# A two-layer decoder trunk on eight cores: norms of the opening in groups, and five edits to the second layer's order

## The chip, the cores and the metric

The kernel runs on the 8 cores of one Trainium2 chip. Each core computes one prompt of 2048 tokens and 16 of the 128 single-token requests; the cores exchange nothing. The metric is the device time of the slowest core, in microseconds (us). In what follows PE is the matrix engine, ACT, DVE and POOL are the scalar, vector and GpSimd engines, and SP issues most of the transfers.

## What is computed

```python
def even_layer(h, ...):                       # layer 0
    q, k, v, g, a_low, hb, gate_b, gate_c, z_b = split(h @ w_in)
    o, s_new = gla_mix(q, k, v, log_a, s0)    # gated linear attention, causal
    o = rmsnorm(o) * silu(g)
    y = gate_b * dwconv3(gate_c * hb) * silu(z_b)
    out = concat([o, y]) @ w_out

def odd_layer(h, buf, ...):                   # layer 1
    a, a_gate, z = split(h @ w_in + b_in, 3)
    u = a * sigmoid(a_gate)
    y = causal_dwconv31(u, buf)
    y = silu(layernorm(y + b_dw)) * silu(z)
    return y @ w_out + b_out

x = x + layer(rmsnorm(x))                     # both layers, then a final rmsnorm
```

## The kernel before

Every engine's program is written out by hand, in order, with semaphores between the engines; there is no scheduler. Matrix products are bf16 with f32 sums in the eight PSUM banks. Three stages follow one another.

**Opening and short convolution (P1).** The 17 tiles of x (16 of 128 tokens, and the 16 single tokens) come in by SP's queue into eight slots, are normed, transposed by PE and written as hT. For each tile t, `n` means: ACT squares the row and sums it (L1104), takes Ln (L1106) and Exp (L1108), which gives the factor, and DVE multiplies the row by it (L1409, counted by the semaphore dve_xn). `x` means: PE transposes the normed tile (L648), and DVE writes it into hT (L1414). `pc.b` means: the projection of channel block c (0 to 7) for token block b (0 to 4), 32 matmuls of PE (L665) in four PSUM banks, of which ACT reads two (L1116, and L1118 with Silu) and DVE the others (L1427 to L1453). A piece c.b can run when the tiles of token block b are in hT; block 0 holds tiles 0 to 3, block 1 tiles 4 to 6, block 2 tiles 7 to 9, block 3 tiles 10 to 12, block 4 the rest. The string P1SEQ gives the order, and PE, ACT and DVE all walk through it, each doing its own share. POOL's queue brings the weights of block c (Wsc). Before that, SP waits for dve_xn 7 ahead of tile 7's load (L403), and POOL waits for dve_xn 5 ahead of the second block's weights.

**Linear attention (P2).** 16 steps of 128 tokens. The change does not touch it.

**Second layer (C).** Steps c = 0 to 8. In step c below 8, PE projects channel block c for five token blocks (`pe_cproj`, L952, 16 matmuls each), ACT takes the sigmoid of the gate (L1337), and DVE writes u (L1680). SP writes u to device memory (`ud`), reads it back in another layout (`X`), and one step later PE runs the convolution of the block (`pe_conv`, L967) with band matrices that POOL builds from the taps (`Wcv`, L612, read from `wtap`). DVE adds the bias and SP writes the result to `yd`. In steps 1 to 4 DVE also computes the taps of the single tokens (`dve_taps_s`, L1705 and L1708), on `scct`, which SP loads in step 0 behind the reads of X. POOL adds the output bias to the residual rows xo 0 to 7 (`pool_row`, L605). After the steps PE runs the z projections (`pe_z`, L999), the layer norm's statistics, and spreads them by a product with a one-hot matrix `row` (`pe_bc`, L1016). Then for each of four blocks b of 512 tokens: DVE applies the norm (`dve_ln`, L1731, L1735), ACT takes Silu (`act_sl`, L1304), POOL multiplies by the gate (L638) into ycT, and PE makes eight half rows cout (`pe_cout`, L1025), which DVE adds to the residual (`dve_add`, L1758). In blocks 2 and 3 the output bias enters by one more matmul per half row (L1023). ACT squares each finished row (L1311), and DVE scales it (`dve_fin`, L1764). The result row q leaves by SP.

The four PSUM banks 0 to 3 are handed out in a ring to z, cout and the small product xq(1), in the order of the list in `rz`.

Of the kernel before, what the change touches and what calls it, by code (L numbers as in the profile page):

```python
# [56 lines left out]
def build_nc():  # L57
# [543 lines left out]
    def pool_row(q):  # L601

        pool.wait_ge(S("bobc_in"), 16)
        pool.wait_ge(*xo_in(q))
        pool.tensor_tensor(out=xo[q], in0=xo[q], in1=bobc, op=ALU.add).then_inc(S("pool_row"), 1)  # L605

    def pool_C():
        pool.wait_ge(S("wtap_in"), 32)
# [20 lines left out]
        for b in range(4):  # L629
            for c in range(8):  # L630
# [1352 lines left out]
```

## Time and profile before

| | |
|---|---|
| median of 3 runs | 1041.49 us (1039.01 to 1043.82) |
| profiled execution, its own time | 1042.38 us |
| its span on the slowest core (core 2) | 1041.3 us |
| spans of the eight cores | 1031.5 to 1041.3 us |
| mean granted clock of PE | 0.953 to 0.959 of full speed |
| PE busy | 913.2 us, 88% |
| DVE, ACT, POOL busy | 536.3, 480.3, 211.0 us |

Busy time is an average over three unlike stages, so it doesn't tell by itself what a change is worth; the stretch that an edit touches does. Times on the trace are microseconds from the start of the span. A clock of 1.00 is 2.4 GHz and 0.50 is 1.2 GHz.

### The profile page before, as it was taken

How to read it: one execution, taken by the hardware profiler on the slowest of the kernel's cores; microseconds unless marked ns; L12 is line 12 of the kernel's file. 1: busy time of each engine (PE TensorE's matmuls, PEld its weight loads, DVE VectorE, ACT ScalarE, POOL GpSimd, SP SyncE). 2: the span in 40 equal slices, each digit the busy share in tenths (PEclk: the TensorE clock that was granted, in tenths of full speed). 3: DMA queues.
4: the chain of work that ended last, by engine and by line, in shares of the span. 5: the costliest groups of instructions: out<-in, count | busy, mean ns of one | idle time of the engine just before them, and what ended most of it. 6: DMA issues, size and time to landing. Idle time of an engine off the chain costs nothing.

```text
span 1041.3 us, 17916 instructions; the slowest of 8 cores (1031.5 to 1041.3 us)
## 1 busy us (share of the span) xinstructions
PE 913.2 (88%) x5711; PEld 484.3 (47%) x5711; DVE 536.3 (52%) x978; ACT 480.3 (46%) x966; POOL 211.0 (20%) x213
## 2 busy tenths in 40 slices
PE   2679799999979899999999999986799999689985
PEld 1345455555534444444444544443455555354422
DVE  3357646556545455555544444442455334167765
ACT  3367622222225556666555544551233435446462
POOL 0200010000011222222000000103476665044330
PEclk9789989999979999999999999998799999989998
DMA  7497059910025444434111111585288663533724
GB/s 186 76 241 130 1 82 170 174 22 1 1 85 118 152 132 140 124 128 136 61 62 42 42 41 42 109 185 142 93 182 190 186 170 107 153 98 122 226 118 184
DMA packets 64455, 121.21 MB, mean 116 GB/s; under 512 B 6751, under 2 KB 41071, under 8 KB 63181
## 3 DMA queue, kind: packets, MB, share of 16 engines
q1 hardware_dynamic: 51213, 75.76, 24.0%
q0 software_dynamic: 13152, 44.31, 21.5%
q8 instruction: 49, 0.80, 0.3%
q14 instruction: 41, 0.34, 0.1%
HBM read 108.90 MB, written 40.57 MB: 144 GB/s over the span
## 4 chain that ended last, share of the span: by engine, by line
PE 71%; ACT 10%; DMA 8%; issue 5%; DVE 4%; SPq 2%; POOL 1%; ACTq 0%; DVEq 0%; POOLq 0%
PE ps L665 22%; PE ps L724 11%; PE ps L952 8%; PE ps L1025 5%; PE ps L800 5%; PE ps L792 5%; PE ps L999 4%; PE ps L967 3%; DMA glas<-sb_s0r 2%; DMA ud<-sb_cc 1%; DMA sb_rr<-x 1%; ACT L1217 1%; ACT sb_xn L1215 1%; DMA sb_cc<-scct 1%; ACT sb_om L1172 1%
## 5 line engine op out<-in xcount | busy, mean ns | idle before, releaser
L665 PE MATMUL ps<-sb_hT,sb_Wsc 128*128 128x416 bf16 (+1 forms) x1280 | 234.7, 347 | 5.5 <-DVE sb_hT L1414 5.5
L665 PEld LDWEIGHTS ps<-sb_hT,sb_Wsc 128*128 128x128 bf16 x1280 | 127.6, 100 | 110.0 <-issue 17.7
L724 PE MATMUL ps<-sb_rr,sb_hT 128*128 128x512 bf16 x768 | 176.0, 384 | 0.0
L952 PE MATMUL ps<-sb_hT,sb_rr 128*128 128x416 bf16 (+1 forms) x640 | 115.7, 343 | 16.5 <-DVE sb_cc L1680 16.5
L724 PEld LDWEIGHTS ps<-sb_rr,sb_hT 128*128 128x128 bf16 x768 | 74.9, 99 | 85.9 <-issue 6.4
L612 POOL TENSOR_TENSOR sb_cc<-sb_cc 128x640 bf16<-128x640 f32 x64 | 79.3, 1274 | 105.3 <-PE ps L967 69.3
L952 PEld LDWEIGHTS ps<-sb_hT,sb_rr 128*128 128x128 bf16 x640 | 62.6, 99 | 67.3 <-issue 20.0
L559 POOL DMA_DIRECT2D sb_s0r<-sgla x32 | 22.6, 708 | 239.7 <-DVE sb_yT L1453 140.8
L1215 ACT ACTIVATE sb_xn<-sb_xt 128x1024 bf16<-128x1024 f32 x16 | 16.9, 1057 | 116.7 <-PE ps L825 98.6
L1337 ACT ACTIVATE sb_cc<-ps,sb_smalls 128x416 f32<-128x416 f32 (+1 forms) x40 | 24.2, 604 | 97.0 <-PE ps L952 97.0
L1680 DVE SCALAR_TENSOR_TENSOR sb_cc<-ps,sb_smalls,sb_cc 128x416 bf16<-128x416 f32 (+1 forms) x40 | 37.9, 948 | 52.2 <-ACT sb_cc L1337 52.0
L1025 PE MATMUL ps<-sb_rr,sb_cc 128*128 128x512 bf16 x256 | 61.5, 394 | 2.6 <-POOL sb_cc L638 2.6
L792 PE MATMUL ps<-sb_Wob,sb_yT 128*128 128x512 bf16 x256 | 61.5, 384 | 0.0
L638 POOL TENSOR_TENSOR sb_cc<-sb_cc 128x512 bf16<-128x512 f32 x32 | 43.0, 1353 | 77.9 <-ACT sb_cc L1304 64.6
L800 PE MATMUL ps<-sb_rr,sb_omTf 128*128 128x512 bf16 x256 | 58.6, 382 | 0.0
L999 PE MATMUL ps<-sb_hT,sb_rr 128*128 128x512 bf16 x256 | 56.9, 382 | 0.0
L1116 ACT COPY sb_rr<-ps 128x416 f32<-128x416 f32 (+1 forms) x40 | 20.1, 503 | 77.4 <-PE ps L665 77.4
L1439 DVE SCALAR_TENSOR_TENSOR sb_tb<-sb_ub,sb_smalls,sb_tb 128x416 f32<-128x416 f32 (+1 forms) x40 | 25.8, 645 | 57.3 <-ACT sb_tb L1120 57.3
L1544 DVE TENSOR_TENSOR sb_xt<-ps,sb_xt 128x512 f32<-128x512 f32 x32 | 22.1, 692 | 62.5 <-PE ps L800 62.5
L1118 ACT ACTIVATE sb_szb<-ps 128x416 f32<-128x416 f32 (+1 forms) x40 | 20.6, 514 | 64.7 <-PE ps L665 64.5
L648 PE MATMUL ps<-sb_identb,sb_rr 128*128 128x128 bf16 (+1 forms) x136 | 13.7, 263 | 37.6 <-DVE sb_rr L1409 37.6
L1514 DVE SCALAR_TENSOR_TENSOR sb_Ut<-sb_Ut,sb_dec,ps 128x256 f32<-128x256 f32 x60 | 26.1, 478 | 33.8 <-PE ps L767 33.8
(242 smaller groups left out, 1378.5 us busy)
## 6 DMA issues: line engine op xcount, KB each, us to landing
sb_rr<-x SPq DMA_DIRECT2D x16, 512.0 KB, 16.6
sb_xt<-x SPq DMA_DIRECT2D x16, 512.0 KB, 3.8
sb_s0r<-sgla POOLq DMA_DIRECT2D x32, 256.0 KB, 3.1
glas<-sb_s0r POOLq DMA_DIRECT2D x32, 256.0 KB, 3.1
x1d<-sb_xt SPq DMA_DIRECT2D x16, 512.0 KB, 2.9
sb_rr<-x1d SPq DMA_DIRECT2D x16, 512.0 KB, 8.3
yd<-sb_cc SPq DMA_DIRECT2D x64, 128.0 KB, 3.6
sb_cc<-yd SPq DMA_DIRECT2D x32, 256.0 KB, 4.3
```

The source lines that it names most:

```text
L612: pool.tensor_tensor(out=Wcv[g % 8].rearrange("k m (p c) -> k (m p) c", p=8), in0=eye16.rearrange("k (o c) -> k o c", o=1).broadcast_to([1 ...
L638: pool.tensor_tensor(out=ycT[b % 2][:, c, :], in0=sl[k % 2], in1=szc[u % 10][:, 512 * (b % 2):512 * (b % 2 + 1)], op=ALU.mult).then_inc(S( ...
L665: mm = pe.matmul(bk(key)[:, :n], Wsc[c % 5][:, g, kc, :], hT[:, kc, 416 * b:416 * b + n], start=(kc == 0), stop=(kc == 7))
L724: mm = pe.matmul(bk((nm, t))[:nt(t), :], hT[:, kc, col0(t):col0(t) + nt(t)], WG[nm][:, kc, :], start=(kc == 0), stop=(kc == 7))
L792: pe.matmul(bk(key)[:], yT[:, c, col0(t):col0(t) + 128], Wob[:, c, n * 512:(n + 1) * 512], start=(c == 0), stop=False)
L800: mm = pe.matmul(bk(key)[:], omTf[:, kc * 128:(kc + 1) * 128], Wot[:, kc, n * 512:(n + 1) * 512], start=False, stop=(kc == 7))
L952: mm = pe.matmul(bk(key)[:, :n], Wab[c][:, kc, g, :], hT[:, kc, 416 * b:416 * b + n], start=(kc == 0), stop=(kc == 7))
L967: mm = pe.matmul(bk(key)[:, 256 * i:256 * (i + 1)], Wcv[g % 8][:, m, :], X[c % 2][:, g % 8, 4 - m:260 - m], start=(m == 0), stop=(m == 4))
L999: mm = pe.matmul(bk(key)[:], Wz[:, c, kc, :], hT[:, kc, 1024 * h + 512 * j:1024 * h + 512 * (j + 1)], start=(kc == 0), stop=(kc == 7))
L1025: mm = pe.matmul(bk(key)[:], ycT[b % 2][:, c, 128 * p:128 * (p + 1)], Woc[:, c, n * 512:(n + 1) * 512], start=(b < 2 and c == 0), stop=(c ...
L1215: act.activation(out=xn1[:], in_=xt[t % 2][:], func=AF.Square, accum_out=ssq1[:, t:t + 1]).then_inc(S("act_ssq1"), 1)
L1680: dve.scalar_tensor_tensor(out=uc[c % 2][:, :, 52 * b:52 * b + np_ // 8], in0=pa[:, :np_].rearrange("k (n p) -> k p n", p=8), scalar=bias, ...
```

## The change

**Opening.** `act_x` takes a range of tiles: it squares all of them, and then takes one Ln and one Exp over their columns. P1SEQ has single norms up to tile 6, then three groups m7.9, m10.12 and m13.16, each written behind a piece; pieces 0.3 and 1.3 move ahead of 2.0 to 2.2. SP no longer waits ahead of tile 7, and POOL loads the second block's weights at dve_xn 3 instead of 5.

**Second layer.** (1) `dve_taps_s` moves from steps 1 to 4 to steps 3 to 6. (2) The one-hot matrix and the first group of y are loaded in step 8, ahead of the last yd writes. (3) The bias of blocks 2 and 3 is added to the residual rows by POOL (`pool_row` 8 to 15) from a second copy of the bias, bobc2, which SP loads into hT's first block; PE's 16 bias matmuls are gone. (4) xq(1) stands behind cout of block 2 on PE and behind four rows on ACT, and DVE's use of it moves into block 3. (5) Row 15 is squared, scaled and written in two halves.

```diff
-P1SEQ = """n0 n1 x0 n2 x1 n3 x2 x3 p0.0 n4 n5 x4 n6 x5 x6 p0.1 n7 p1.0 x7 n8 p1.1 n9 x8 x9 p0.2 n10 p1.2 x10 n11 p2.0 n12 x11 p2.1 x12
-p2.2 p0.3 n13 p1.3 x13 n14 p2.3 x14 n15 x15 n16 x16 p0.4 p1.4 p2.4"""
+P1SEQ = """n0 n1 x0 n2 x1 n3 x2 n4 x3 n5 n6 p0.0 x4 x5 x6 p0.1 m7.9 p1.0 x7 p1.1 m10.12 x8 x9 p0.2 x10 p1.2 x11 x12
+p0.3 m13.16 p1.3 p2.0 x13 p2.1 x14 p2.2 x15 x16 p2.3 p0.4 p1.4 p2.4"""
+    bobc2 = hT[:, 0, 0:TOK].bitcast(F32)
-        elif t == 7:
-            sp.wait_ge(S("dve_xn"), 7)
...
             if c > 0:
+                if c == 8:
+                    sp.wait_ge(S("pool_wcv"), 64)
+                    sp.dma_start(out=row, in_=D["c_row"]).then_inc(S("row_in"), 16)
+                    sp_y(0)
                 sp.wait_ge(*is_read(("cy", 4 * c - 1)))
...
-        sp_y(0)
         sp_y(1)
-        sp.dma_start(out=row, in_=D["c_row"]).then_inc(S("row_in"), 16)
...
+        sp.dma_start(out=bobc2, in_=D["bobc"]).then_inc(S("bobc_in"), 16)
         for p in range(4):
             sp.dma_start(out=xo[12 + p], in_=rows(x1d, 3, p)).then_inc(xo_in(12 + p)[0], 16)
...
-        pool.wait_ge(S("dve_xn"), 5)
+        pool.wait_ge(S("dve_xn"), 3)
...
+                if b == 3 and c % 2:
+                    pool_row(8 + c // 2)
+        for q in range(12, 16):
+            pool_row(q)
...
-        if b >= 2:
-            pe.matmul(bk(key)[:], trib[0:1, :], boutb[:, n * 512:(n + 1) * 512], start=True, stop=False)
...
         pe_cout_b(1)
+        pe_cout_b(2)
         pe_xq(1)
-        pe_cout_b(2)
         pe_cout_b(3)
...
+    def act_x(t0, t1):
+        for t in range(t0, t1 + 1):
...
+            act.activation(out=xn0[t % 6][:n, :], in_=xr[t % 8][:n, :], func=AF.Square, accum_out=ssq0[:n, t:t + 1]).then_inc(S("act_xsq"), 1)
+        act.wait_ge(S("act_xsq"), t1 + 1)
+        act.activation(out=rstd0[:, t0:t1 + 1], in_=ssq0[:, t0:t1 + 1], func=AF.Ln, scale=1.0 / 1024, bias=eps_r[:, 0:1]).then_inc(S("act_xln"), t1 - t0 + 1)
+        act.wait_ge(S("act_xln"), t1 + 1)
+        act.activation(out=rstd0[:, t0:t1 + 1], in_=rstd0[:, t0:t1 + 1], func=AF.Exp, scale=-0.5).then_inc(S("act_xrs"), t1 - t0 + 1)
...
-                if 1 <= c < 5 and b < 2:
-                    dve_taps_s(2 * c - 2 + b)
+                if 3 <= c < 7 and b < 2:
+                    dve_taps_s(2 * c - 6 + b)
...
+            if i == 4:
+                dve.wait_ge(S("act_r2s"), 1)
...
-        for i in range(4):
+        for i in range(3):
             dve_fin(12 + i)
+        dve.wait_ge(S("act_r2"), 10)
+        for n in range(2):
+            half = xo[15][:, 512 * n:512 * (n + 1)]
+            dve.scalar_tensor_tensor(out=half, in0=half, scalar=rstd2[:, 15:16], in1=fgbc[:, 512 * n:512 * (n + 1)], op0=ALU.mult, op1=ALU.mult).then_inc(S("dve_fin"), 1)
```

**What moves in the opening.** This is ACT's program before, from the norm of tile 7 on; L1104 is the square, L1106 the Ln, L1108 the Exp, L1116 to L1120 are ACT's share of a piece.

```order
L1104 ACTIVATE sb_rr,sb_ssq<-sb_rr 128x1024
L1106 ACTIVATE sb_rstd<-sb_ssq,sb_eps_r 128x1
L1108 ACTIVATE sb_rstd<-sb_rstd 128x1
L1116 COPY sb_rr<-ps 128x416
L1118 ACTIVATE sb_szb<-ps 128x416
L1120 ACTIVATE sb_tb<-sb_ub,sb_smalls 128x416
L1104 ACTIVATE sb_rr,sb_ssq<-sb_rr 128x1024
```

This is ACT's program of the changed kernel from the same norm on (L1112 square, L1114 Ln, L1116 Exp, L1124 to L1128 a piece).

```order
L1112 ACTIVATE sb_rr,sb_ssq<-sb_rr 128x1024 x3
L1114 ACTIVATE sb_rstd<-sb_ssq,sb_eps_r 128x3
L1116 ACTIVATE sb_rstd<-sb_rstd 128x3
L1124 COPY sb_rr<-ps 128x416
L1126 ACTIVATE sb_szb<-ps 128x416
L1128 ACTIVATE sb_tb<-sb_ub,sb_smalls 128x416
L1124 COPY sb_rr<-ps 128x416
L1126 ACTIVATE sb_szb<-ps 128x416
L1128 ACTIVATE sb_tb<-sb_ub,sb_smalls 128x416
L1112 ACTIVATE sb_rr,sb_ssq<-sb_rr 128x1024 x3
```

Before, each norm stands alone between pieces (the pattern goes on so), and Silu and Ln alternate at every tile; now three squares, one Ln and one Exp stand together, with two pieces between the groups. The same regrouping stands on DVE, where three scalings (L1427) now stand ahead of a piece and, in the second group, ahead of the writes of tiles 8 and 9 to hT.

**What moves on SP at the end of the convolution.** This is SP's program before; `yd<-sb_cc` is a write of convolved channels, `sb_cc<-yd` a read of them for the norm, `sb_cc<-c_row` the one-hot matrix.

```order
L481 DMA sb_rr<-x1d 128x1024
L485 DMA yd<-sb_cc 16x8x256 x16
L543 DMA sb_cc<-yd 128x4x128 x8
L489 DMA sb_cc<-c_row 128x1024
L492 DMA ccs<-sb_cc 16x1024
L493 DMA ccp<-sb_cc 30x1024
L495 DMA sb_rr<-fgbc 128x1024
```

And of the changed kernel:

```order
L480 DMA sb_rr<-x1d 128x1024
L488 DMA yd<-sb_cc 16x8x256 x8
L484 DMA sb_cc<-c_row 128x1024
L549 DMA sb_cc<-yd 128x4x128 x4
L488 DMA yd<-sb_cc 16x8x256 x8
L549 DMA sb_cc<-yd 128x4x128 x4
L493 DMA ccs<-sb_cc 16x1024
L494 DMA ccp<-sb_cc 30x1024
L496 DMA sb_rr<-fgbc 128x1024
```

The one-hot matrix and four of the reads now stand ahead of the last eight writes.

**What moves on POOL at the end.** Before, the program ends with the eighth row addition and 32 products by the gate:

```order
L605 TENSOR_TENSOR sb_rr<-sb_rr 128x1024
L612 TENSOR_TENSOR sb_cc<-sb_cc 128x640 x8
L605 TENSOR_TENSOR sb_rr<-sb_rr 128x1024
L612 TENSOR_TENSOR sb_cc<-sb_cc 128x640 x8
L605 TENSOR_TENSOR sb_rr<-sb_rr 128x1024 x2
L638 TENSOR_TENSOR sb_cc<-sb_cc 128x512 x32
```

Of the changed kernel the end is this, with L611 the row addition and L643 the product:

```order
L618 TENSOR_TENSOR sb_cc<-sb_cc 128x640 x8
L611 TENSOR_TENSOR sb_rr<-sb_rr 128x1024 x2
L643 TENSOR_TENSOR sb_cc<-sb_cc 128x512 x26
L611 TENSOR_TENSOR sb_rr<-sb_rr,sb_hT 128x1024
L643 TENSOR_TENSOR sb_cc<-sb_cc 128x512 x2
L611 TENSOR_TENSOR sb_rr<-sb_rr,sb_hT 128x1024
L643 TENSOR_TENSOR sb_cc<-sb_cc 128x512 x2
L611 TENSOR_TENSOR sb_rr<-sb_rr,sb_hT 128x1024
L643 TENSOR_TENSOR sb_cc<-sb_cc 128x512 x2
L611 TENSOR_TENSOR sb_rr<-sb_rr,sb_hT 128x1024 x5
```

One row addition stands behind every second product of the last block, and five behind the last one.

## Rows read from the trace of the kernel before

**Rows 1.** PE's waits: line, whom it waited for; us in total, times, longest.
```profile
PE ps L648 <- DVE sb_rr L1409: 37.6, 10, 9.9
PE ps L952 <- DVE sb_cc L1680: 16.5, 2, 15.8
PE ps L1016 <- DMA sb_cc<-c_row: 10.2, 1, 10.2
...
PE ps L1023 <- DVE sb_rr L1758: 4.2, 1, 4.2
```
**Rows 2.** Timeline of PE, opening: start, us, instruction, count [idle before <-releaser].
```profile
44.27 14.32 PE L665 MATMUL ps<-sb_hT,sb_Wsc 128*128 128x416 bf16 x64 [1.59 <-DVE sb_hT L1414]
...
72.38 13.92 PE L665 MATMUL ps<-sb_hT,sb_Wsc 128*128 128x416 bf16 x64 [1.58 <-DVE sb_hT L1414]
...
98.83 17.04 PE L665 MATMUL ps<-sb_hT,sb_Wsc 128*128 128x416 bf16 x96
...
132.04 18.28 PE L665 MATMUL ps<-sb_hT,sb_Wsc 128*128 128x400 bf16 x97 [0.65 <-DVE sb_hT L1414]
```
**Rows 3.** Timelines of ACT and DVE, opening.
```profile
53.88 1.04 ACT L1104 ACTIVATE sb_rr<-sb_rr 128x1024 bf16<-128x1024 f32 x1
...
55.09 1.28 ACT L1106 ACT_TABLE_LOAD   x1
...
35.83 0.59 DVE L1453 TENSOR_TENSOR sb_yT<-sb_tb,sb_szb 128x416 bf16<-128x416 f32 x1 [0.17 <-DVE sb_szb L1448]
...
68.78 0.75 DVE L1409 TENSOR_SCALAR sb_rr<-sb_rr,sb_rstd 128x1024 bf16<-128x1024 f32 x1 [0.33 <-ACT sb_rstd L1108]
...
70.91 1.23 DVE L1414 TENSOR_TENSOR sb_hT<-ps,sb_smalls 128x1024 bf16<-128x1024 bf16 x1 [0.24 <-PE ps L648]
```
**Rows 4.** SP's longest wait in the first 150 us.
```profile
SPq L403 <- DVE sb_rr L1409: 35.1, 1, 35.1
```
**Rows 5.** Around the taps: timelines, a window (PE, PEld, DVE, ACT, POOL, clock, DMA), landings.
```profile
734.73 8.11 PE L952 MATMUL ps<-sb_hT,sb_rr 128*128 128x416 bf16 x32 [15.79 <-DVE sb_cc L1680]
...
732.31 0.66 DVE L1705 TENSOR_TENSOR sb_cc<-sb_cc 128x480 f32<-128x480 f32 x1 [17.16 <-DMA sb_cc<-scct]
...
716.95 3.65 SPq L473 DMA_DIRECT2D sb_cc<-ud  x8
...
735.00:740.00 5.00, 5.00 (x17) 2.24 (x16) 1.67 (x3) 0.00 (x0) 0.00 (x0) 0.53 0.00 0
...
sb_cc<-scct SPq DMA_DIRECT2D x1, 1920.0 KB, 11.0
...
sb_cc<-ud SPq DMA_DIRECT2D x1, 64.0 KB, 4.0
...
ud<-sb_cc SPq DMA_DIRECT2D x1, 512.0 KB, 10.9
```
**Rows 6.** Timeline of PE, from the statistics' spreading to the first output block.
```profile
912.45 3.75 PE L1016 MATMUL ps<-sb_cc 128*128 128x128 f32 x16 [10.19 <-DMA sb_cc<-c_row]
...
928.55 2.03 PE L1016 MATMUL ps<-sb_cc 128*128 128x128 f32 x16
933.15 15.66 PE L1025 MATMUL ps<-sb_rr,sb_cc 128*128 128x512 bf16 x64 [2.57 <-POOL sb_cc L638]
```
**Rows 7.** The last stage: timelines of POOL, DVE and PE, and a row's load.
```profile
874.44 2.35 POOL L605 TENSOR_TENSOR sb_rr<-sb_rr 128x1024 f32<-128x1024 f32 x1
...
988.63 4.95 POOL L638 TENSOR_TENSOR sb_cc<-sb_cc 128x512 bf16<-128x512 f32 x4 [12.32 <-PE ps L1025]
...
958.58 2.24 DVE L1764 SCALAR_TENSOR_TENSOR sb_rr<-sb_rr,sb_rstd 128x1024 f32<-128x1024 f32 x1
...
1030.73 6.06 DVE L1764 SCALAR_TENSOR_TENSOR sb_rr<-sb_rr,sb_rstd 128x1024 f32<-128x1024 f32 x5
...
998.22 0.39 PE L1023 MATMUL ps<-sb_cc,sb_trib 1*128 1x512 bf16 x1
...
sb_rr<-x1d SPq DMA_DIRECT2D x1, 512.0 KB, 11.2
```

More of the change, by code:

```diff
@@ L511, in sp_C @@
         for b in range(1, 4):
-            for p in range(4):
+            for p in range(4 if b < 3 else 3):
                 sp_out(b, p)
@@ L517, in sp_C @@
                     sp.dma_start(out=D["ys"][:, 256 * j:256 * (j + 1)], in_=xos[32 * j:32 * j + NS, :]).then_inc(S("out_ys"), 16)
+        for n in range(2):
+            sp.wait_ge(S("dve_fin"), 16 + n)
+            sp.dma_start(out=rows(D["y"], 3, 3)[:, 512 * n:512 * (n + 1)], in_=xo[15][:, 512 * n:512 * (n + 1)]).then_inc(S("out_last"), 16)
+        for q in range(7, 15):
+            sp.wait_ge(*xo_out(q))
+        sp.wait_ge(S("out_last"), 32)
         sp.wait_ge(S("out_ccs"), 48)
         sp.wait_ge(S("out_ys"), 64)
-        for q in range(4, 16):
-            sp.wait_ge(*xo_out(q))
     def sp_out(b, p):
@@ L537, in sp_y @@
         if L < 2:
-            for i in range(2):
-                sp.wait_ge(S("y_out%d" % i), 128 * 4)
+            sp.wait_ge(S("y_out0"), 128 * 4)
+            sp.wait_ge(S("y_out1"), 128 * (2 + 2 * L))
         else:
@@ L601, in pool_row @@
     def pool_row(q):
-        pool.wait_ge(S("bobc_in"), 16)
+        pool.wait_ge(S("bobc_in"), 16 if q < 8 else 32)
         pool.wait_ge(*xo_in(q))
-        pool.tensor_tensor(out=xo[q], in0=xo[q], in1=bobc, op=ALU.add).then_inc(S("pool_row"), 1)
+        pool.tensor_tensor(out=xo[q], in0=xo[q], in1=bobc if q < 8 else bobc2, op=ALU.add).then_inc(S("pool_row"), 1)
     def pool_C():
@@ L1021, in pe_cout @@
         pe.wait_ge(*is_free(key))
-        if b >= 2:
-            pe.matmul(bk(key)[:], trib[0:1, :], boutb[:, n * 512:(n + 1) * 512], start=True, stop=False)
         for c in range(8):
-            mm = pe.matmul(bk(key)[:], ycT[b % 2][:, c, 128 * p:128 * (p + 1)], Woc[:, c, n * 512:(n + 1) * 512], start=(b < 2 and c == 0), stop=(c == 7))
+            mm = pe.matmul(bk(key)[:], ycT[b % 2][:, c, 128 * p:128 * (p + 1)], Woc[:, c, n * 512:(n + 1) * 512], start=(c == 0), stop=(c == 7))
         mm.then_inc(*fills(key))
@@ L1390, in act_C @@
         act_fin(1, 4, 8)
+        for i in range(4):
+            act_sq(8 + i)
+            act_fin(2 + i, 8 + i, 9 + i)
         act.wait_ge(*is_full(("xq", 1)))
@@ L1465, in dve_P1 @@
         for kind, c, b in p1_steps():
-            if kind == "n":
-                dve_x(c)
+            if kind in "nm":
+                for t in range(c, b + 1):
+                    dve_x(t)
             elif kind == "x":
```

54 lines of the change are left out of this document (25 added, 29 removed).

## The prediction

> **What bounds the kernel now.** I began with the table of cores: all eight lie within 1% of each other at nearly one clock, so one core's trace speaks for all. PE is busy 88% of the span, and in the long middle it never rests, so what can be won is what PE loses elsewhere. The list of PE's waits [rows 1] names it: 37.6 us before the transposes of the opening, 16.5 in the second layer's projections (one wait of 15.8), 10.2 at the one-hot product, 4.2 in the last output blocks. For each I then read the timelines of the engine waited for, and the granted clock beside it, since PE comes out of a long wait at 1.2 GHz: in the slice after the 15.8 us it is 0.53 of full speed [rows 5]. A removed wait gives back that slow stretch too.
>
> **Taps, one-hot matrix.** These two are plain. DVE sits 17.2 us in front of its first tap because scct lands late [rows 5]: SP issues it at about 721 and it takes 11.0. DVE's next u is behind it in its program, PE's next product behind that. From step 3 on scct has long landed. PE keeps its products from 734.73 - 15.79 = 718.9 on; the two pieces left then take 5.7 instead of 8.1, by 17.04 us for three pieces at full clock [rows 2, 5]. Gain 15.8 + 2.4 = 18.2. What comes late next is X: the last of its eight reads is issued at 716.95 + 3.65 - 0.4 = 720.2 and lands 4.0 later, 724.2, while PE wants it at 718.9 + 5.7 = 724.6. Just in time. One step on, the write of u stands behind scct; a write behind such a load took 10.9 [rows 5]. Issued near 727 it lands at 737 to 738, the reads follow 3.6 + 4 later, 745 to 745.5, and PE wants them at 744.6 (four convolutions of 1.5 and five projections of 2.8 later). I book a loss of 0.7: **-17.5**, with bounds of -19 and -13 (the loads of w_z, which POOL now also issues earlier, share the queue).
>
> The one-hot matrix is now issued when POOL has built its last band matrix, which is before its row addition at 874.4 [rows 7]; so it lands some 20 us ahead of need. PE saves the wait of 10.2 and the low clock behind it: 3.75 against 2.03 for the same 16 products [rows 6], and some 0.5 on the z product that follows. The chain behind it, DVE, ACT, POOL and then cout, starts at the end of the same product, so its 2.6 us wait of PE [rows 6] stays. **-12.4**, bounds -13 and -9 (the second group of y still goes behind the last writes; its first use is four tiles into the norm).
>
> **Opening.** Here the parts pull both ways, and I walked the new order by the old durations: a square with its sum 1.2 us, a table load 1.28, a scaling 0.7, a write to hT 1.2 [rows 3], a piece 5.7 at full clock [rows 2].
> - Norms 4 to 6 now come ahead of piece 0.0. DVE ended that piece at 36.4 [rows 3]; norm 4 delays it by 0.6, and three writes to hT follow at once: 37.0 + 3.6 = 40.7, so piece 0.1 starts at 40.9 instead of 44.3: -3.4.
> - 0.1 and 1.0 take 14.3 as before [rows 2], to 55.2. The group m7.9 is behind ACT's share of 0.1 (50.7): three squares 3.5, table load, Ln and Exp 1.9, so tile 7 is scaled at 57.0 and PE waits 2 us. Piece 1.1 ends at 63.8; the lead is 0.9.
> - The group m10.12 is behind ACT's share of 1.1 (64.8, since DVE's u there waits for tile 7's hT): 70.4; three scalings 2.2, hT of 8 and 9 2.4: piece 0.2 starts at 75.1, before 72.4 [rows 2]. Now 2.7 behind. This is the price of grouping: tiles 8 and 9 wait for norms that only block 3 needs.
> - 0.2 and 1.2 with a transpose end at 89.7, 11 and 12 at 90.9, and DVE's share of 1.2 and the hT of 11 and 12 end at 94.5. From there nothing waits: six pieces 34.1 and five transposes 2.2, block 4 at 131.0. Before, it started at 132.04 and ran its first 96 products in 18.3 instead of about 16.5 [rows 2], because PE had idled. So 1.0 + 1.8, less 0.8 for a new slow stretch behind the 3.8 us idle at 91 (none or 1.7): **-2.0**.
> SP's wait of 35 us ahead of tile 7 [rows 4] is gone and the rows come some 20 us earlier, but by this walk no norm waits for a row any more either way, nor a piece for its weights; the loads gain nothing of their own. Bounds: -7 if the engines slip past each other better than I add up, +3 if m13.16 (four squares, 7 us of ACT) holds PE through the PSUM banks.
>
> **The last stage.** PE loses 16 bias products, each some 0.32 between its neighbours (0.39 by the row [rows 7]): 5.1. xq(1) goes behind block 2, so cout(2,0) need not wait for DVE's sixth addition, which was the 4.2 [rows 1]. Against that stands POOL. Its first product of block 3 runs at 988.6 [rows 7], then a second, then row 8, which has to have landed: 979.5 + 11.2 [rows 7] + 1.3 for the bias load ahead of it = 992.0. With 1.24 for each product (4.95 for four) and 2.35 for a row addition [rows 7] the sixth product ends at 1001.8 and the last at 1006.6. ACT's last Silu waits for the sixth, and the factor for rows 4 to 7 is made behind it (Silu 0.8, square 1.3, table load, Ln and Exp 1.9): 1005.9, some 4 us later than now. From 1006 DVE is the bound: 14 additions of 0.6, 11 scalings of 1.2, two halves of 0.65 and the 0.5 of the single tokens, 23.4: 1029.4. Then POOL's remaining five row additions collide with DVE's scalings. When DVE's scaling met a POOL product it took 2.24 instead of 1.28 [rows 7]; six such meetings make +5.4, 1034.8. Before, DVE ended at 1036.8 [rows 7]. The halves give nothing, because row 15's factor was ready before DVE came to it; the smaller last transfer gives at most 0.4. By this row -2.0. If nothing collides PE's own pace is next: its last product at 1025.4, and 6.8 of DVE's work behind, -3.8 to -5. If each scaling waits out a whole row addition, I get 1036.0, -0.8. I take **-1.5**, bounds -6 and +2.
>
> The Trainium skill, SBUF — State Buffer, "SBUF: two separate sides", says that DVE with two SBUF inputs and GpSimd take an exclusive lock for the whole instruction, so the loser blocks fully. It speaks against moving the bias to POOL; by it this term is -0.8 and the sum 32.7 instead of 33.9. The row of 2.24 has the size of waiting out the rest of a 1.27 us product, and so agrees, but no row shows a scaling against a 2.35 us addition.
>
> **Sum.** 17.5 + 12.4 + 2.0 + 1.5 = 33.4. The profiled execution took 1042.38: 1009.0. The median of the three runs is 0.9 lower, 1041.49, which gives **1008**.
>
> **Rivals.**
> - *POOL and DVE block each other fully, or the row additions hold block 3's products more than I add up* (end +2), *together with an opening that gains nothing* (+3): 1014 to 1016. For it: the lock; m10.12 on the way of tiles 8 and 9. Against: the meetings would have to fall at the worst moment each time.
> - *The taps' wait returns as a wait for X.* The margins are 0.4 and -0.9 us; scct, the write of u and w_z now meet within 20 us. If both steps' reads land 4 us late, with a slow clock behind each, the term is -9: 1016. Against: writes of u stood behind large loads before too, as that of 10.9 us, and the long waits of PE name no read of X [rows 1].
> - *The opening gains its whole idle.* PE idles 37.6 us there; if rows and weights, not the order of the norms, held it, removing SP's 35 us wait would give 7 or more: 1003. Against: ACT's order holds the norms behind its shares of the pieces, and 1.28 us of table load stands in each [rows 3].
> - *The edits don't do what they say*: the one-hot wait only turns into one for the second group of y, which lands near 906 and is needed at 910. If it slips by 8 us, -8 instead of -12.4: 1012.5.
> - *Slower than before.* The one thing large enough is PE's clock. PE is at full clock in nearly all of the 700 us of the middle. A stretch at half clock costs half its length; to eat 33 us it would have to last over 66 us where there is none now. Denser work ahead of it could bring that, but nothing in the trace does so: low clock is only seen behind idle. From 67 us on it decides: 1043.
>
> **Chances.** The forecast (1004 to 1012.5) 0.60; the first and fourth rival, 1012.5 to 1018, 0.17; X late, up to 1020, 0.08; opening or end better, below 1004, 0.13; slower 0.01; within 0.5% (5.2 us, about what a measurement of this kernel can tell from no change) 0.01. The range takes in the bounds of the terms: 1000 to 1017.
>
> **What would show it.** PE's wait for DVE in the projections gone, and the two pieces behind it 5.7 us; the one-hot product directly behind z(13), about 2.0 us; piece 0.1 starting near 41 and piece 0.2 near 75 with PE waiting some 10 us ahead of it; block 4 near 131; PE's last output product some 2 to 3 us earlier relative to block 1's end than now; DVE's scalings above 2 us while POOL adds rows. I am wrong if PE waits over 2 us for X in steps 2 or 3, if piece 0.2 starts before 70, or if the end from block 1's last product on is more than 6 us shorter or 2 us longer.

## The result and the profile after

The changed kernel took 1014.85 us in the profiled execution and 1016.68 us in another; its ratio to the kernel before is 0.976 (95% interval 0.973 to 0.979), which on the 1040.94 us of before is 1015.6 us. Two more executions, of 1054.4 and 1116.5 us, in which the cores of one die show a lower granted clock, are left out, as are such executions below. I had forecast 1008 and a range of 1000 to 1017. So the range held it, at its upper end, and the forecast was 8 us too low. The table of cores says at once that something is new: before, all eight spans lay within 10 us; now they are 19 us apart.

```profile
core 0: 1013.8 us, clock 0.965
...
core 2: 997.4 us, clock 0.975
core 3: 1008.1 us, clock 0.965
core 4: 995.0 us, clock 0.973
```

The slowest core is now core 0. Its list of PE's waits, beside [rows 1] (line, whom it waited for; us in total, times, longest):

```profile
PE ps L674 <- DVE sb_hT L1432: 22.9, 4, 10.0
PE ps L657 <- DVE sb_rr L1427: 19.0, 5, 9.6
PE ps L976 <- DMA sb_cc<-ud: 11.4, 1, 11.4
PE ps L1032 <- DVE sb_rr L1775: 9.6, 5, 4.5
```

The waits for u (15.8) and for the one-hot matrix (10.2) are gone. In their place stands one of 11.4 us for X, the reads of ud. The waits for X of cores 0 to 7 add up to 11.4, 6.4, 0, 2.9, 0, 4.7, 4.8 and 7.8 us, and the two cores without one are the fast ones. They do not all stand in one place: on cores 0, 3 and 6 the wait is in step 2, on cores 1 and 7 most of it is in step 4 (5.4 and 6.8 us). Nor is it tied to a core: in the other execution core 2 was the slowest, with 1015.6 us. To see what each edit gave, I cut every core's span at four instructions of PE: the first low-rank product (start of the linear attention), the first projection of the second layer, the last convolution product, and the first output product. The cuts are first and last start times of groups such as these (count, duration ns min/median/max, first and last start), of before on core 2, then of after on core 0 and core 2:

```profile
L967 PE MATMUL ps<-sb_cc x320: 269/273/284, 742.7 to 890.0; 128*128 128x256 bf16 x160
```
```profile
L976 PE MATMUL ps<-sb_cc x320: 269/273/421, 717.7 to 877.0; 128*128 128x256 bf16 x160
...
L976 PE MATMUL ps<-sb_cc x320: 269/273/284, 716.7 to 863.2; 128*128 128x256 bf16 x160
```

| us | opening | attention | steps 0 to 8 | to first output | to the end | span |
|---|---|---|---|---|---|---|
| before, slowest (core 2) | 292.1 | 403.0 | 194.9 | 43.2 | 108.1 | 1041.3 |
| after, slowest (core 0) | 287.8 | 400.7 | 188.5 | 30.5 | 106.3 | 1013.8 |
| after, core 2 | 287.8 | 399.7 | 175.7 | 30.4 | 103.8 | 997.4 |
| before, mean of 8 | 291.8 | 401.9 | 191.9 | 43.2 | 107.6 | 1036.5 |
| after, mean of 8 | 287.4 | 400.3 | 182.1 | 30.4 | 105.6 | 1005.8 |

All columns but one gave what was forecast, or more. By my term, worked out on core 2, the steps should have come to about 177, and they were as short as that only on cores 2 and 4.

**Around X.** PE on core 0 at the start of step 2's convolution, and a window with the clock (us, busy time of PE, PEld, DVE, ACT, POOL, then granted clock, DMA share, GB/s):

```profile
723.56 14.13 PE L961 MATMUL ps<-sb_hT,sb_rr 128*128 128x416 bf16 x80
749.13 2.29 PE L976 MATMUL ps<-sb_cc 128*128 128x256 bf16 x10 [11.44 <-DMA sb_cc<-ud]
...
740.00:745.00 5.00, 0.00 (x0) 0.00 (x0) 0.00 (x0) 0.00 (x0) 0.00 (x0) 0.69 1.02 169
745.00:750.00 5.00, 0.87 (x5) 0.64 (x6) 0.00 (x0) 0.00 (x0) 0.00 (x0) 0.50 1.09 320
```

The projections of step 1 run in 14.13 us, without the old wait. Then PE stands, its clock falls to the lower level (1.2 GHz), and the first ten convolution products take 2.29 us instead of 1.26. In the window the DMA engines are full. What fills them is seen in the landing times (issues, KB each, us from issue to landing): on core 0 the first and last of the eight X reads, issued from 729.11 to 733.60, and the first and last of the eight parts of w_z, issued by POOL from 728.95 to 732.66.

```profile
sb_cc<-ud SPq DMA_DIRECT2D x1, 64.0 KB, 4.3
sb_cc<-ud SPq DMA_DIRECT2D x1, 64.0 KB, 15.1
sb_rr<-w_z POOLq DMA_DIRECT2D x1, 256.0 KB, 5.8
sb_rr<-w_z POOLq DMA_DIRECT2D x1, 256.0 KB, 16.4
```

On core 2, w_z is issued at 727.94, but SP issues the X reads from 725.31 on, 3.8 us earlier than core 0, and only the last of them is late, at 5.8 us. That decides 11.4 us against none. Most of the 3.8 us comes from the write of u ahead of the reads, which SP issues behind scct: at 720.00 on core 0, at 718.99 on core 2.

```profile
ud<-sb_cc SPq DMA_DIRECT2D x1, 512.0 KB, 9.1
ud<-sb_cc SPq DMA_DIRECT2D x1, 512.0 KB, 6.2
```

The wait of step 4 has the same shape. On core 1 the first seven X reads land 2.4 to 2.8 us after their issue; then POOL issues w_oc at 768.20, and the eighth read, issued 0.3 us behind it, takes 13.3.

**Opening.** PE's timeline on core 0, as in [rows 2]:

```profile
39.94 14.19 PE L674 MATMUL ps<-sb_hT,sb_Wsc 128*128 128x416 bf16 x64 [6.09 <-DVE sb_hT L1432]
...
71.67 8.07 PE L674 MATMUL ps<-sb_hT,sb_Wsc 128*128 128x416 bf16 x32 [10.02 <-DVE sb_hT L1432]
...
91.18 19.80 PE L674 MATMUL ps<-sb_hT,sb_Wsc 128*128 128x416 bf16 x96 [4.48 <-DVE sb_hT L1432]
...
123.79 26.44 PE L674 MATMUL ps<-sb_hT,sb_Wsc 128*128 128x416 bf16 x153
```

**One-hot product and the end.** PE, then POOL and DVE, as in [rows 6, 7]:

```profile
889.08 1.95 PE L1025 MATMUL ps<-sb_cc 128*128 128x128 f32 x16
...
907.54 13.76 PE L1032 MATMUL ps<-sb_rr,sb_cc 128*128 128x512 bf16 x62 [2.68 <-POOL sb_cc L643]
...
965.84 2.36 POOL L611 TENSOR_TENSOR sb_rr<-sb_rr,sb_hT 128x1024 f32<-128x1024 f32 x1 [1.62 <-DMA sb_rr<-x1d]
...
980.14 16.55 POOL L611 TENSOR_TENSOR sb_rr<-sb_rr,sb_hT 128x1024 f32<-128x1024 f32 x5
...
982.39 2.17 DVE L1781 SCALAR_TENSOR_TENSOR sb_rr<-sb_rr,sb_rstd 128x1024 f32<-128x1024 f32 x1
```

The one-hot product has no wait ahead of it. At the end POOL's additions take 3.3 us each (16.55 for five) instead of 2.36, and DVE's scalings 2.17 instead of 1.27: the two slow each other.

### The profile page after: what moved, and what is told of

Same layout as the page of the kernel before. It is cut to its first block, busy times and chain, and to the rows that moved or that the text cites. A ratio compares the mean times of both kernels' runs of the same rounds, so it can differ in the third digit from the quotient of the medians.

```text
span 1013.8 us, 17809 instructions; the slowest of 8 cores (995.0 to 1013.8 us)
## 1 busy us (share of the span) xinstructions
PE 893.2 (88%) x5635; PEld 480.5 (47%) x5695; DVE 538.5 (53%) x980; ACT 459.1 (45%) x941; POOL 234.6 (23%) x220
## 4 chain that ended last, share of the span: by engine, by line
PE 68%; ACT 11%; DVE 7%; issue 6%; DMA 5%; SPq 1%; POOL 1%; ACTq 0%; DVEq 0%; POOLq 0%; another core or an unknown queue 0%
PE ps L674 21%; PE ps L733 12%; PE ps L961 9%; PE ps L809 5%; PE ps L801 5%; PE ps L1008 3%; PE ps L976 3%; PE ps L1032 2%; DMA sb_cc<-ud 1%; DMA sb_rr<-x 1%; ACT sb_om L1180 1%; ACT L1225 1%; DVE sb_hT L1432 1%; ACT sb_xn L1223 1%; DMA sb_rr<-x1d 1%
## 5 line engine op out<-in xcount | busy, mean ns | idle before, releaser
L733 PE MATMUL ps<-sb_rr,sb_hT 128*128 128x512 bf16 x747 | 173.9, 384 | 1.3 <-issue 0.3
L961 PE MATMUL ps<-sb_hT,sb_rr 128*128 128x416 bf16 (+1 forms) x640 | 113.0, 338 | 0.7 <-DVE sb_cc L1700 0.7
L1032 PE MATMUL ps<-sb_rr,sb_cc 128*128 128x512 bf16 x250 | 58.7, 392 | 12.7 <-DVE sb_rr L1775 9.6
L643 POOL TENSOR_TENSOR sb_cc<-sb_cc 128x512 bf16<-128x512 f32 x32 | 43.0, 1352 | 62.2 <-ACT sb_cc L1312 50.0
L1124 ACT COPY sb_rr<-ps 128x416 f32<-128x416 f32 (+1 forms) x40 | 20.1, 502 | 81.4 <-PE ps L674 81.4
L976 PE MATMUL ps<-sb_cc 128*128 128x256 bf16 x320 | 41.4, 279 | 11.4 <-DMA sb_cc<-ud 11.4
L1032 PEld LDWEIGHTS ps<-sb_rr,sb_cc 128*128 128x128 bf16 x256 | 25.2, 100 | 45.3 <-issue 18.6
```

What stands on the lines that cost most here:

```text
L733: mm = pe.matmul(bk((nm, t))[:nt(t), :], hT[:, kc, col0(t):col0(t) + nt(t)], WG[nm][:, kc, :], start=(kc == 0), stop=(kc == 7))
L961: mm = pe.matmul(bk(key)[:, :n], Wab[c][:, kc, g, :], hT[:, kc, 416 * b:416 * b + n], start=(kc == 0), stop=(kc == 7))
L976: mm = pe.matmul(bk(key)[:, 256 * i:256 * (i + 1)], Wcv[g % 8][:, m, :], X[c % 2][:, g % 8, 4 - m:260 - m], start=(m == 0), stop=(m == 4))
L1032: mm = pe.matmul(bk(key)[:], ycT[b % 2][:, c, 128 * p:128 * (p + 1)], Woc[:, c, n * 512:(n + 1) * 512], start=(c == 0), stop=(c == 7))
```

## The experiments

All of them edit the changed kernel. The columns of the tables are those above.

**The loads of step 0.** scct in four parts, each behind the X reads of one of the steps 1 to 4:

```diff
-                    sp.dma_start(out=scct, in_=D["scct"]).then_inc(S("scct_in"), 16)
...
+                if 1 <= c < 5:
+                    sp.dma_start(out=scct[:, 2 * c - 2:2 * c], in_=D["scct"][:, 2 * c - 2:2 * c]).then_inc(S("scct_in%d" % (c % 2)), 16)
...
```

> The changed kernel (1015 to 1017 us) with the 2 MB of scct read no longer in one piece in step 0 of the second layer, ahead of the second u's write and reads, but two channel groups at a time (0.5 MB) behind the X reads of steps 1 to 4; first use stays in step 3. Theory A (the scct load stands in the DMA engines ahead of the second u and its X, and the slowest cores wait for it at the start of step 2): PE's wait for X falls from 11.4 us on the slowest core to under 2 on every core, the spans draw together near those of cores 2 and 4 now (995 to 998), and the time is 996 to 1001 us, 15 to 20 under the changed kernel. Theory B (the w_z load by GpSimd's queue, issued at 729 us between the X reads, is what holds them): the wait stays at 8 us or more on the slowest core and the time is within 4 us of the changed kernel. Theory C (the cores' memory traffic simply collides in some cores whatever is loaded): the wait wanders to other steps or cores, time 1008 to 1016.

Measured: ratio to before 0.977 (0.969 to 0.985), slowest core 1011.6. No theory fits as it stood. The wait of step 2 is gone on all cores, as A says: the write of u ahead of its X reads now takes 2.6 to 2.9 us (6.2 to 9.1 in the changed kernel), and the reads are issued before w_z. But cores 1, 3, 4 and 6 now wait 7.0 to 8.5 us in step 4. (Cores 2 and 7 are long for another reason, 116.5 and 117.4 us in the last stage, of which more below.) On core 6, PE, then an X read issued just before 770.73 us, w_oc, which POOL issues at that moment, and an X read issued just after it:

```profile
787.55 2.29 PE L977 MATMUL ps<-sb_cc 128*128 128x256 bf16 x10 [8.24 <-DMA sb_cc<-ud]
...
sb_cc<-ud SPq DMA_DIRECT2D x1, 64.0 KB, 3.3
...
sb_rr<-w_oc POOLq DMA_DIRECT2D x1, 2048.0 KB, 15.9
...
sb_cc<-ud SPq DMA_DIRECT2D x1, 64.0 KB, 15.7
```

The reads ahead of the big load take 3.3 us, those behind it 15.7. This is the same picture as with w_z, one load later. It gave a new theory, D: an X read that enters the DMA queues behind the 2 MB (as written) of w_z or w_oc is some 10 to 12 us late, and 1 to 3 us of difference between cores decides which reads those are.

**w_z later**, the eight loads of w_z behind POOL's 24th weight product instead of its 16th:

```diff
-            if g == 15:
+            if g == 23:
```

> The changed kernel (1015 to 1017 us) with only the w_z load moved, from behind GpSimd's 16th weight product to behind its 24th, one step of the second layer later. Theory A (scct is what delays X of step 1): the X reads are still issued near 729 us on core 0, but land without the 4 MB of w_z beside them: the wait for X falls from 11.4 us by 3 to 5 at most, time 1010 to 1014 us. Theory B (w_z is what holds them): the wait for X falls under 2 us on every core, time 996 to 1001 us. Should w_z come to lie beside the next step's u and X, a new wait of a few us would stand in step 3.

Measured: 0.978 (0.976 to 0.980), slowest core 1015.7. Theory B has the place right, but not the time: the wait in step 2 is gone, though scct still stands where it did and the write of u takes 5.6 to 11.1 us, but cores 0, 1, 2, 4 and 6 wait 7.9 to 11.8 us for X in step 4. On core 0 w_oc is issued at 762.90, behind the first X read (2.7 us), and the other seven take 12.9 to 13.2. On core 4 w_oc is issued at 767.6, and the write of u, which takes 12.5 us from 759.0 on, lets the X reads start only at 771.6. Moving one burst only lets the next one hit. Together with e1 this says what the wait in step 2 needs: a late write of u and w_z beside the reads. It goes when either scct or w_z is moved. Five cores also wait 2.9 us for u in step 3: there a tap product of DVE, 0.65 us by itself, stands 5.0 us beside POOL's issues of w_z and a row addition. That comes back in e5.

**Taps early:**

```diff
-                if 3 <= c < 7 and b < 2:
-                    dve_taps_s(2 * c - 6 + b)
+                if 1 <= c < 5 and b < 2:
+                    dve_taps_s(2 * c - 2 + b)
```

> The changed kernel (1015 to 1017 us) with only the taps of the last token on VectorE put back into steps 1 to 4 of the second layer, so that they wait for scct as before. By the prediction's own term the wait of 12.5 us and the slow clock behind it return: +17 to +19 us on a core that has no wait for X now (cores 2 and 4: 995 to 997 go to 1013 to 1016). If the wait for X that core 0 shows now (11.4 us) is the same lateness in another place, it vanishes as the taps' wait comes back, so core 0 rises by only 5 to 8 us from 1013.8: time 1019 to 1024 us, with all eight spans within 8 us of one another. Rival: the wait for X is caused by something else (the rest of the change) and stays: both waits add, time 1028 to 1034.

Measured: 0.992 (0.987 to 0.997). That ratio is no measure of the edit: in the profiled execution (1038.62 us) cores 6 and 7 come to the first low-rank product only at 308 us, the others at 285 to 288, and the granted clock of core 6 is 0.76 from 60 to 120 us and 0.81 in the 60 us behind it (core 0: 0.86 and 1.00). The other six have spans of 1008.5 to 1018.9. Cores 2 and 4 rise to 1013.9 and 1014.0, as expected, and core 0 by only 2.3, to 1016.1. On the six, PE waits for u 10.9 to 14.5 us again, and for X at most 1.6. The steps take 191.2 on the mean of those six cores, as before the change (191.9). So the waits don't add. In the kernel before, the reads of X were safe from w_z: on core 2 (SP's and POOL's issues)

```profile
747.67 5.16 SPq L473 DMA_DIRECT2D sb_cc<-ud  x8
...
753.93 4.31 POOL L619 DMA_DIRECT2D sb_rr<-w_z  x8
```

the last read is issued by 752.8 and the burst begins 1.1 us later. Without the wait for scct this order is gone. What the taps' move is worth depends on what comes next: 9.8 us here on the mean, 16.2 with nothing in its way (191.9 against 175.7).

**Opening as before** (old order, norms row by row, both old waits):

> The changed kernel (1015 to 1017 us) with the opening alone as before: the old order, norms row by row, and the old waits of SP and GpSimd ahead of the eighth x row and of the second weight load. The first layer then should start its later work where it did before (first low-rank product near 291 to 292 us on cores 0 and 2, 287.8 in the changed kernel): +3 to +4.5 us on every core, time 1018 to 1021 us. Prediction's term: +2. Rival: the opening's gain is lost before the end, since the wait for X that the slowest core has takes it up: 1014 to 1017 us, no difference.

Measured: 0.980 (0.978 to 0.983), slowest core 1017.0. The first low-rank product comes at 291.3 on the mean of the cores, against 287.4: the opening alone gives 3.9 us. The steps take 178.0 on the mean against 182.1, as fewer cores wait for X here, so in this one execution the mean of the spans is only 1.4 us longer. The times of all four executions, 1018.0 to 1022.4 against 1014.9 and 1016.7, say that the opening's gain isn't lost on the way, but not to the microsecond.

**w_z and w_oc in pieces:**

```diff
-                for c in range(8):
-                    pool.dma_start(out=Wz[:, c], in_=D["w_z"][c]).then_inc(S("wz_in"), 16)
...
-                pool.dma_start(out=Woc, in_=D["w_oc"]).then_inc(S("woc_in"), 16)
+            if g >= 15 and g % 3 == 0:
+                i = (g - 15) // 3
+                if i < 8:
+                    pool.dma_start(out=Wz[:, i], in_=D["w_z"][i]).then_inc(S("wz_in"), 16)
+                elif i < 16:
+                    pool.dma_start(out=Woc[:, i - 8], in_=D["w_oc"][:, i - 8]).then_inc(S("woc_in"), 16)
```

> The changed kernel (1015 to 1017 us) with the loads of w_z and w_oc (each 2 MB written to SBUF) no longer in one burst each, behind GpSimd's 16th and 32nd weight product, but in eight pieces each, one behind every third weight product from the 16th on. Theory D (formed on the runs so far: an X read that enters the DMA queues behind such a burst lands 12 to 16 us after its issue instead of 2.5, and whether it does is decided by 1 to 3 us of difference between the cores): PE waits for X under 2 us on every core, the eight spans lie within 5 us of one another, time 996 to 1001 us. Theory A (scct, which still stands in front of the second u here, is what matters): core 0's kind of wait stays at 5 us or more, time 1005 to 1014. Theory C (traffic of other cores): waits of 5 us or more stay somewhere, time over 1008. A core on which VectorE stands 13 us behind GpSimd's row additions (seen on 3 of 40 cores so far) would add 10 us to that core's span.

Measured: 0.976 (0.973 to 0.979), slowest core 1014.5; no faster, but for another reason. No wait for X is longer than 1.1 us any more, though scct still stands where it did and the write of u still takes 6.2 to 11.2 us: that part of theory D holds, and A and C fall. In its place every core waits three times for u, 2.6 to 3.2 us each. On core 3, PE, DVE and POOL:

```profile
752.16 5.68 PE L964 MATMUL ps<-sb_hT,sb_rr 128*128 128x416 bf16 x32 [2.57 <-DVE sb_cc L1703]
...
745.78 4.62 DVE L1728 TENSOR_TENSOR sb_cc<-sb_cc 128x480 f32<-128x480 f32 x1
750.50 0.65 DVE L1731 TENSOR_REDUCE sb_cc<-sb_cc 128x16 f32<-128x480 f32 x1
...
745.07 2.50 POOL L618 TENSOR_TENSOR sb_cc<-sb_cc 128x640 bf16<-128x640 f32 x2
747.53 2.34 POOL L611 TENSOR_TENSOR sb_rr<-sb_rr 128x1024 f32<-128x1024 f32 x1
```

The first tap product of DVE, 0.65 us by itself, stands until 750.4, when POOL's two products and its row addition are over (749.9). Two issues of 0.6 us between POOL's products had pushed its work 1.2 us later in the step, onto the taps. In the changed kernel the tap products take 1.1 us at most on cores 0, 2 and 4; on the other five, all with a wait for X, the longest takes 1.4 to 3.2, so a weaker form of the collision was there already.

**Taps behind POOL's work**, on top of that:

```diff
-                if 3 <= c < 7 and b < 2:
-                    dve_taps_s(2 * c - 6 + b)
+                if 3 <= c < 7 and 2 <= b < 4:
+                    dve_taps_s(2 * c - 8 + b)
```

> The kernel with w_z and w_oc in pieces (e5, 1016 us) with the two taps of each of steps 3 to 6 moved from behind the first and second part of u to behind the third and fourth, where GpSimd's weight products of that step are over. Theory L (in e5 a product of VectorE with two operands in SBUF stood 4.6 to 5.2 us instead of 0.65 while GpSimd's products ran back to back beside it, and PE waited 2.6 to 3.2 us for u in steps 3, 5 and 6): no such product over 1.2 us, PE's waits for u under 1 us, and, with the waits for X gone as in e5, all spans at 996 to 1002 and the time 996 to 1003. Rival: the pieces of w_z and w_oc themselves slow the step (GpSimd's or the memory's side), the waits for u stay and the time is 1012 to 1017.

Measured: 0.963 (0.960 to 0.966), all spans between 994.5 and 1000.9. The tap product takes 0.65 us, no wait of PE for u or X over 0.7 us is left in the steps, and these take 175.7 or 175.8 us on each of the eight cores. On core 3:

```profile
752.44 0.65 DVE L1728 TENSOR_TENSOR sb_cc<-sb_cc 128x480 f32<-128x480 f32 x1
```

This settles the steps. The 12.8 us that core 0 lost there (188.5 against 175.7) are 11.4 of waiting behind w_z and 1.4 of slow clock. On these cores the slow stretch did not grow with the wait: core 3, which waited only 2.95 us, lost another 2.8 in it (its first three groups of ten convolution products took 2.29, 2.31 and 1.78 us instead of 1.26).

**Opening in another order:**

```diff
-n0 n1 x0 n2 x1 n3 x2 n4 x3 n5 n6 p0.0 x4 x5 x6 p0.1 m7.9 p1.0 x7 p1.1 m10.12 x8 x9 p0.2 x10 p1.2 x11 x12
-p0.3 m13.16 p1.3 p2.0 x13 p2.1 x14 p2.2 x15 x16 p2.3 p0.4 p1.4 p2.4
+n0 n1 x0 n2 x1 n3 x2 n4 x3 n5 n6 p0.0 x4 x5 x6 p0.1 m7.9 p1.0 x7 x8 x9 p1.1 m10.12 p0.2 x10 x11 x12 p1.2
+m13.16 p0.3 p1.3 p2.0 x13 p2.1 x14 p2.2 x15 x16 p2.3 p0.4 p1.4 p2.4
```

> The changed kernel (1015 to 1017 us) with only the opening's order changed: the transposes and hT writes of tiles 8 and 9 go ahead of piece 1.1 and so ahead of the norms of 10 to 12; those of 11 and 12 ahead of piece 1.2; the norms of 13 to 16 ahead of piece 0.3. If PE's waits of 10.0 us ahead of piece 0.2 and 4.5 us ahead of piece 0.3 come from hT writes queued behind grouped norms, piece 0.2 starts at 63 to 66 us instead of 71.7 and the first low-rank product at 276 to 281 us instead of 286 to 288. Rival: the rows or weights arrive no sooner, PE then waits for a load instead, and the first low-rank product stays above 284. The time itself: the cores without a wait for X gain all of it (985 to 990), the slowest keeps its wait: 1003 to 1011 us.

Measured: 0.967 (0.961 to 0.973). PE on core 0:

```profile
62.78 5.79 PE L674 MATMUL ps<-sb_hT,sb_Wsc 128*128 128x416 bf16 x32 [1.18 <-DVE sb_hT L1432]
```

Piece 0.2 starts at 62.8 instead of 71.7, at full clock, and the first low-rank product at 272.7 on the mean instead of 287.4: 14.7 us, beyond what I expected, since the slow stretches behind the waits go too. The edit moves three things at once (tiles 8 and 9, tiles 11 and 12, the norms of 13 to 16), and no run tells them apart; piece 0.2 alone comes 8.9 us earlier. The cores without a wait for X end at 981.2 to 982.4. The slowest, core 6 with 1007.0, waits 5.7 us for X, but is the slowest for a reason of the last stage. DVE and POOL there:

```profile
961.30 13.31 DVE L1781 SCALAR_TENSOR_TENSOR sb_rr<-sb_rr,sb_rstd 128x1024 f32<-128x1024 f32 x1 [5.06 <-ACT sb_rstd L1326]
...
962.02 11.51 POOL L611 TENSOR_TENSOR sb_rr<-sb_rr,sb_hT 128x1024 f32<-128x1024 f32 x5
```

One scaling of 1.27 us stands through a block product and five row additions of POOL, and ends behind the last of them. PE waits for the banks; on this core the last stage takes 118.6 us instead of some 104 to 107. It is seen on 4 of the 72 core traces (nine kernels) with the row additions on POOL: here, on two cores of e1 and on one of e4. On the other 68 the two engines alternate, as on core 0 above.

**Bias back on TensorE** for blocks 2 and 3, its row read into hT's place; the halves and xq(1) stay as changed:

```diff
+        if b >= 2:
+            pe.matmul(bk(key)[:], trib[0:1, :], boutb[:, n * 512:(n + 1) * 512], start=True, stop=False)
...
-                if b == 3 and c % 2:
-                    pool_row(8 + c // 2)
-        for q in range(12, 16):
-            pool_row(q)
```

> The changed kernel (1015 to 1017 us) with only the output bias of the third and fourth block back on TensorE (16 products of one row, about 0.38 us each, so about 6 us of PE in a stage where it waits 2.3 and 4.5 us) and no row additions on GpSimd there; the last row in halves stays. By the prediction's term (2.0 us gained by the bias on GpSimd) the stretch from GpSimd's first product of block 3 to the end, 52.1 us in the changed kernel, becomes 54. By the rule of a full lock between VectorE and GpSimd it becomes 52.9. If the sixteen products fit wholly into PE's waits it stays at 52 or falls to 50, as VectorE's scalings go back from 2.0 to 1.27 us. In each case VectorE's scaling of 13.3 us behind five row additions, seen on 3 of 40 cores, cannot happen. Time 1013 to 1018 us, as the wait for X is untouched.

Measured: 0.973 (0.969 to 0.976), slowest core 1012.3 with its wait for X as expected. From the first output product to the end it is 102.9 to 103.9 us (mean 103.6) against 103.7 to 107.5 (mean 105.6) in the changed kernel: 2.0 us better without POOL, though PE has 16 products more. The stretch that my three figures were for, 52.1 us on core 0 of the changed kernel, is 48.4 here: only the last of the three had that sign, and none the size.

**Everything together.** First pieces, scct apart and the order of e6, but taps still in their place:

> Three edits on the changed kernel: w_z and w_oc in pieces, scct in four pieces over steps 1 to 4, and the opening in the new order. If the wait for X is gone on all cores and the opening gains 7 to 10 us, all spans lie at 986 to 992 and the time is 987 to 993 us. If only the opening gains: 1003 to 1011. If neither: 1012 to 1017.

Measured: 0.963 (0.959 to 0.968), spans 994.6 to 1001.2. The opening's gain is there (272.6), but the steps take 187.4, since the taps meet POOL as in e5 (4.6 and 5.2 us). So it is the case in which only the opening gains, at its lower edge: 1002.5 to 1003.4 us. Then with the taps behind POOL's work and the bias on TensorE:

> All mends on the changed kernel together: w_z and w_oc in pieces, scct in four pieces, taps behind the third and fourth part, the opening in the order of e6, bias of the third and fourth block on TensorE. First low-rank product near 272 us, no wait for X or u over 1.5 us, first output product at 873 to 877 us and 103.8 us from there to the end, as on each core of e7: spans 976 to 982 on all cores, time 977 to 984 us. If theory L is wrong: 990 to 1000.

Measured: 985.8 us median, 0.947 (0.945 to 0.949), spans 980.9 to 984.1: opening 272.9, attention 399.6, steps 175.8, 30.4, end 103.8. The waits are gone as expected, but the whole lies some 2 us above what I had expected (spans to 982, time to 984), since the first output product comes at 878.7 and not by 877. And with the norms of tiles 7 to 9 ahead of piece 0.1:

> As e10, with the norms of tiles 7 to 9 put ahead of piece 0.1 instead of behind it in the order of ScalarE and VectorE. PE stood 6.1 us for piece 0.1's hT and 0.4 and 1.2 us for the tiles behind it; if the norms fit into ScalarE's idle time there, piece 0.2 starts 1 to 2 us sooner: time 1 to 2 us under e10. If they delay the reading of piece 0.1's banks instead, PE waits inside pieces 0.1 and 1.0 and it is 0 to 3 us over e10.

Measured: 982.5 us median, 0.943 (0.941 to 0.945), spans 976.6 to 981.8, opening 270.2 on the mean: 3.3 us under e10, where 1 to 2 were expected. This is the best version: 5.7% under the kernel before and 33 us under the changed one.

## Why the prediction was off by 8 us

The sum had four terms. Against them, from slowest core to slowest core:

| term | forecast | slowest core | mean of 8 |
|---|---|---|---|
| taps (steps 0 to 8) | -17.5 | -6.4 | -9.8 |
| one-hot matrix | -12.4 | -12.7 | -12.8 |
| opening (with attention) | -2.0 | -6.6 | -6.1 |
| last stage | -1.5 | -1.8 | -2.0 |
| sum | -33.4 | -27.5 | -30.7 |

**Taps: this is the step that failed**, at "I book a loss of 0.7". That the wait of 15.8 and the slow clock behind it would go was right: on core 2 the steps take 175.7 instead of 194.9, 19.2 us less, where I had 18.2 ahead of that loss (16.2 on the mean of the cores, whose old waits were 12.6 to 16.4). The chain up to the reads was right too. The second layer starts 6.6 us earlier on core 0 than it did on core 2 before, so my 727 for the second write of u becomes 720.4 (it was 720.0), and my 744.6 for PE's need of X becomes 738.0 (it was 737.7). I gave the write 10.9 us, and it took 9.1. But I timed X by scct and u's write alone, and wrote in brackets that w_z "shares the queue" without giving it a time. POOL's issue moved with the steps to 729 us, right among the X reads, and the last of them landed 15.1 us after its issue, not 4.0. My own sign of being wrong, a wait of over 2 us for X in steps 2 or 3, came on cores 0, 3, 5 and 6. The second rival had the place (a wait for X), the size (1016) and the slow clock, and I gave it 0.08. It named scct, the write of u and w_z, but let each read come only 4 us late. scct by itself is not enough, as with w_z and w_oc in pieces nobody waits; it has its share in step 2, where it delays u's write into w_z's burst (e1), and none in step 4, where the burst is w_oc.

That the range held the time was in part luck. The term fell out of its own bounds (-13 at the least, -6.4 on the slowest core), and the opening's extra 4.6 us made up for most of that; without them the time would be near 1020, outside the range. The first rival's band, 1014 to 1016, holds the time as well, but its opening that gains nothing did not come. The metric made the miss worse. The time is the slowest core's, and a margin of under 1 us is no margin on eight cores which differ by 1 to 3 us at that point.

**One-hot matrix: right**, in size and in every check. PE has no wait for the second group of y.

**Opening: right in mechanism, too small.** Undone alone it is worth 3.9, not 2.0; the other 1.7 to 2.3 of its row are in the attention's column, which differs by 6 us between cores of one run, and stay open. Piece 0.1 started at 39.9 (forecast 40.9), and PE waited 10.0 ahead of piece 0.2 (forecast some 10), but that piece started at 71.7, not 75.1. I had let PE wait 2 us for tile 7's transpose and put ACT's share of piece 1.1 at 64.8; the wait was 0.4, and the squares of m10.12 began at 61.8. The price that I named for the grouping, tiles 8 and 9 behind norms that only block 3 needs, was real: taking it away, with the same for tiles 11 and 12 and for the last norms, gave 14.7 us (e6). So the opening held 19 us in all (291.8 to 272.7), over nine times my term.

**Last stage: right in the sum, wrong in its parts.** I took the bias on POOL for a gain. It is a loss of 2.0, and the halves with xq(1)'s new place give 4.0 together (107.6 before, 103.6 in e7); no run tells these two apart. The row of 2.24 that I went by was repeated (scalings of 2.17 beside POOL), and POOL's own additions, which I left at 2.35, grew to 3.3. The Trainium skill, SBUF — State Buffer, "SBUF: two separate sides", says that DVE with two SBUF inputs and GpSimd lock each other out for a whole instruction. That spoke against this edit (by it I had the term at -0.8; the sum of 33.9 beside it is the one with the row's 2.0, not with the 1.5 that I took). The runs bear it out, in e5 and e6 beyond the one instruction: DVE stood through three POOL instructions in a row (4.62 us) and through six (13.31).

**Slower than before** did not come. PE's mean granted clock on core 0 is 0.965, against 0.954 on the slowest core before, and the one stretch at the lower level within its steps begins at 741.9, inside the wait for X.

## What to carry to other kernels

When a wait is removed, everything behind it moves forward against the loads that other queues issue by their own count; give each of these a time and ask whether the small, urgent reads enter the queues ahead of it or behind it. Cut bulk loads that nobody needs soon into pieces that fit between the urgent ones; each cut costs its engine an issue, and the work shifted by that may land on somebody else. Judge such a margin on all cores at once: the changed kernel and the one with scct apart both had cores at 995 us and still took over 1010.

## What the hardware showed that I had not expected

- A transfer of 64 KB took 2.1 to 4.2 us from issue to landing with no burst ahead of it and 12 to 15.7 us when it was issued up to a few us behind 2 MB of weights of another engine's queue, while one issued 0.3 us ahead of the burst was not held up (3.5 us in e1). Behind one 256 KB piece by itself it took up to some 7 us (e5).
- A DVE instruction with two operands in SBUF can stand through several back-to-back POOL instructions: 0.65 us became 4.6 to 5.2, 1.27 became 13.3. In e2 what it stood through were POOL's issues of w_z and one addition (5.0 us). More often the two take turns, and then both are slower (1.27 to 2.17, and 2.36 to 3.3). Which of the two it is differed between cores that ran the same program.
